# Block 2's output taken by rows in order, with its convolution outputs turned once, and block 3's first rows and weights inside its last steps

## What was changed

The three first convolution outputs, and the fourth after the last job, are transposed once, tile by tile, from PSUM written back in place to SBUF so that 128 neighbouring positions lie together; step i of the output stage then takes rows 128 i to 128 i + 127. Gates and pooled rows come in four quarters of 512 positions, the first before the last job ends, and all reads of them are contiguous. The last job's rows have a place of their own (hy_t2_last) and its gate tile is loaded after them. The split of w_out goes in three portions (weights 0 to 3, 4 and 5, 6 and 7). Four weight tiles of block 3 in place of two are loaded and split in the last steps; rows 0 to 511 of the result are loaded back there, transposed between the matmuls of step 15, and split. Some places in SBUF move. The diff, cut to its core:

```diff
@@ -1777,6 +1777,7 @@
     L.KT, L.AK = view("hy_kt", al(4096), 32, 128), view("hy_ak", al(4096), 32, 128)
     L.KR, L.KI = view("hy_kr", al(4096), 32, 128), view("hy_ki", al(4096), 32, 128)
     L.AD, L.DD, L.T2 = view("hy_ad", al(4096), 32, 128), view("hy_dd", al(4096), 32, 128), view("hy_t2", al(4096), 32, 128)
+    L.T2_last = view("hy_t2_last", c.R0 + 6144, 32, 128)
     L.WX = view("hy_wx", al(4096), 32, 128)
     high = [view(f"hy_dec{4 + q}", al(512), 512) for q in range(4)]
     L.WI = view("hy_wi", al(4096), 32, 128)
...
@@ -1822,6 +1823,7 @@
         if i < 6:
             f("kgen", i + 2)
     f("ainv", 6)
+    f("turns", 7)
     f("ainv", 7)
 
 
...
@@ -1928,8 +1930,8 @@
             e.dma_start(c.GD[4 + i - 3], L.GT).then_inc(*L.y_st[i - 3].up(i - 1))
         b_store(i)
         if i == 7:
-            o2_last_loads(e, c)
-            e.wait_ge(*c.by_dve["ai", 6, 3])
+            hy_last_rows(e, c)
+            break
         if i in (3, 4):
             e.wait_ge(*L.y_st[i - 3][i - 1])
         elif i == 0:
...
@@ -1945,6 +1947,22 @@
             d_load(i + 1)
         if i == 6:
             o2_early_loads(e, c)
+
+
+def hy_last_rows(e, c):
+    L = c.hy
+    hy_b_stored(e, c, 7)
+    rows = L.SH[2].rearrange("b q n -> (b q) n").rearrange("(p m) n -> p m n", m=32)
+    for g in range(4):
+        e.dma_start(L.T2_last[:, 8 * g:8 * g + 8, :], rows[:, 8 * g:8 * g + 8, :]).then_inc(*L.b_ld[g].up(7))
+    e.wait_ge(*L.prod[7, 7])
+    o2_chunk(e, c, 0, "p")
+    e.wait_ge(*c.by_dve["ai", 6, 3])
+    e.dma_start(L.GT[:, :], c.GD[8 + 4 * (JOBS[7][0] + 1) + JOBS[7][1]]).then_inc(*L.g_ld.up(7))
+    e.wait_ge(*L.pe["binv", 7, 7])
+    o2_chunk(e, c, 0, "z1")
+    for k in range(4, 8):
+        o2_weights(e, c, k)
 
 
 def hy_b_store(e, c, i, g, done):
...
@@ -2036,6 +2054,11 @@
                     hy_b_store(e, c, i, g // 2, L.b_st)
         elif name == "db" and i < 6:
             hy_decay(e, c, i + 2, range(8))
+        elif name == "turns":
+            o2_weights_high(e, c, range(0, 4))
+            for q in range(3):
+                u_put_act(e, c, q, range(4))
+            o2_weights_high(e, c, range(4, 6))
 
     hy_phases(phase)
 
...
@@ -2097,6 +2118,8 @@
                 e.wait_ge(*L.pe["ainv", i, jg])
                 to = L.GT if i in (2, 3) else L.U[:, i % 2, :]
                 e.tensor_tensor(to[:, js], c.banks["ai", i, jg][:, :], L.GT[:, js], ALU.mult).then_inc(*c.by_dve.up(("ai", i, jg)))
+        elif name == "turns":
+            o2_weights_low(e, c, range(0, 4))
 
     hy_phases(phase)
 
...
@@ -2187,8 +2210,12 @@
                 p = take_bank(e, c, ("ai", i, jg))
                 for e_ in range(2):
                     n2 = 16 * e_ + 4 * jg
-                    t = e.matmul(p[:, :], L.WAI[:, e_, :], flat(L.T2[:, n2:n2 + 4, :]), start=e_ == 0, stop=e_ == 1)
+                    t = e.matmul(p[:, :], L.WAI[:, e_, :], flat((L.T2_last if i == 7 else L.T2)[:, n2:n2 + 4, :]), start=e_ == 0, stop=e_ == 1)
                 t.then_inc(*L.pe.up(("ainv", i, jg)))
+        elif name == "turns":
+            for q in range(3):
+                for jg in range(4):
+                    u_turn(e, c, q, jg)
 
     hy_phases(phase)
 
...
@@ -2203,108 +2230,159 @@
 def o2_early_loads(e, c):
 
     L, H = c.b2, c.hy
-    e.wait_ge(*H.pe["ks", 7, 7])
-    for k in range(3):
-        o2_weights(e, c, k)
     e.wait_ge(*H.a_st[7, 3])
     for q in range(2):
         e.wait_ge(*H.y_st[q].end())
         e.dma_start(L.UT[0][:, q, :], c.GD[4 + q]).then_inc(*L.u_ld.up(q))
+    e.wait_ge(*H.pe["ks", 7, 7])
+    e.wait_ge(*c.by_dve["kg", 7, 7])
+    for k in range(4):
+        o2_weights(e, c, k)
 
 
 def o2_more_loads(e, c):
 
     L, H = c.b2, c.hy
     e.wait_ge(*H.pe["db", 7, 7])
-    for k in range(3, 6):
-        o2_weights(e, c, k)
-
-
-def o2_last_loads(e, c):
-
-    L, H = c.b2, c.hy
-    e.wait_ge(*H.prod[7, 7])
-    for k in range(6, 8):
-        o2_weights(e, c, k)
-    for q in range(2):
-        e.dma_start(L.ZT[0][:, q, :], c.GD[q]).then_inc(*L.z_ld[0].up(q))
-
-
-def o2_weights_low(e, c):
+    o2_chunk(e, c, 0, "z0")
+
+
+def o2_chunk(e, c, q, part=None):
+
+    L, ts = c.b2, slice(512 * q, 512 * q + 512)
+    for r in range(2):
+        if part in (None, f"z{r}"):
+            e.dma_start(L.ZT[r][:, :, ts], c.GD[2 * r:2 * r + 2, :, ts].rearrange("q p t -> p q t")).then_inc(*L.z_ld[q % 2].up((q, r)))
+    for r in range(2):
+        if part in (None, "p"):
+            e.dma_start(L.YP[r][:, :, ts], c.Y[4 + 2 * r:6 + 2 * r, :, ts].rearrange("q p t -> p q t")).then_inc(*L.yp_ld[q % 2].up((q, r)))
+
+
+def o2_chunk_free(e, c, q):
+    e.wait_ge(*c.b2.o_dve["gate", 4 * q, 0])
+    e.wait_ge(*c.b2.o_act["hi", 4 * q, 1])
+
+
+def o2_weights_low(e, c, some):
     L = c.b2
-    for k in range(8):
+    for k in some:
         e.wait_ge(*c.wo_hi[2, k])
         e.scalar_tensor_tensor(L.WO[k][:, 1024:2048], L.woraw[k][:, 1024:2048], o2_gain(c, k), L.WO[k][:, 0:1024], ALU.mult, ALU.subtract) \
             .then_inc(*c.wo_lo_dve.up((2, k)))
 
 
+def o2_weights_high(e, c, some):
+    L = c.b2
+    for k in some:
+        e.wait_ge(*L.wo_ld[k][k])
+        e.activation(L.WO[k][:, 0:1024], L.woraw[k][:, 1024:2048], ACT.Copy, scale=o2_gain(c, k)).then_inc(*c.wo_hi.up((2, k)))
+
+
+def u_turn(e, c, q, jg):
+    L = c.b2
+    p = take_bank(e, c, ("ut", q, jg))
+    if q < 2:
+        e.wait_ge(*L.u_ld[1])
+    else:
+        e.wait_ge(*c.by_dve["ai", 4 + q, 3 if q == 2 else jg])
+    for j in range(4):
+        t = e.transpose(p[:, j * 128:(j + 1) * 128], L.UT[q // 2][:, q % 2, (4 * jg + j) * 128:(4 * jg + j + 1) * 128], c.ident)
+    t.then_inc(*L.o_pe.up(("ut", q, jg)))
+
+
+def u_put(c, q, jg):
+
+    to = c.b2.UT[q // 2][:, q % 2, :].rearrange("p (n j) -> p j n", j=16)[:, 4 * jg:4 * jg + 4, :]
+    return to, c.banks["ut", q, jg].rearrange("p (j n) -> p j n", j=4)
+
+
+def u_put_act(e, c, q, groups):
+    e.wait_ge(*c.b2.o_pe["ut", q, 3])
+    for jg in groups:
+        to, p = u_put(c, q, jg)
+        e.activation(to, p, ACT.Copy).then_inc(*c.by_act.up(("ut", q, jg)))
+
+
+def u_put_dve(e, c, q, groups):
+    e.wait_ge(*c.b2.o_pe["ut", q, 3])
+    for jg in groups:
+        to, p = u_put(c, q, jg)
+        e.tensor_copy(to, p).then_inc(*c.by_dve.up(("ut", q, jg)))
+
+
 def o2_gain(c, k):
 
     return c.col(("norm_h_g_2", "norm_p_g_2")[k // 4])[:, k % 4:k % 4 + 1]
-
-
-def tile_rows(X, i):
-
-    return X.rearrange("(n j) d -> j n d", j=16)[i]
 
 
 def o2_sp(e, c):
     L, H, A = c.b2, c.hy, c.A
-    e.wait_ge(*H.pe["binv", 7, 7])
-    hy_b_stored(e, c, 7)
-    for r in range(2):
-        for q in range(2):
-            e.dma_start(L.YP[r][:, q, :], c.Y[4 + 2 * r + q]).then_inc(*L.yp_ld[r].up(q))
-    for q in range(2):
-        e.dma_start(L.ZT[1][:, q, :], c.GD[2 + q]).then_inc(*L.z_ld[1].up(q))
+    o2_chunk(e, c, 1)
     e.wait_ge(*c.by_dve["ai", 7, 3])
     e.dma_start(L.pg, A["post_norm_g_2"][0, :].partition_broadcast(128)).then_inc(*L.pg_ld.up(0))
 
     def x_ld(i):
         if i >= 2:
             e.wait_ge(*L.x2_st[i % 2][i - 2])
-        e.dma_start(L.X[:, i % 2, :], tile_rows(c.X1, i)).then_inc(*L.x_ld[i % 2].up(i))
+        e.dma_start(L.X[:, i % 2, :], c.X1[i * 128:(i + 1) * 128, :]).then_inc(*L.x_ld[i % 2].up(i))
 
     for i in range(2):
         x_ld(i)
     for i in range(16):
+        if i in (0, 4):
+            o2_chunk_free(e, c, i // 4)
+            o2_chunk(e, c, i // 4 + 2)
+        if i == 15:
+            b3_first_loads(e, c)
         e.wait_ge(*L.o_pool[i])
-        e.dma_start(tile_rows(c.X2, i), L.X[:, i % 2, :]).then_inc(*L.x2_st[i % 2].up(i))
+        e.dma_start(c.X2[i * 128:(i + 1) * 128, :], L.X[:, i % 2, :]).then_inc(*L.x2_st[i % 2].up(i))
         if i + 2 < 16:
             x_ld(i + 2)
-        if i == 13:
-            e.wait_ge(*L.o_pe["turn", 15])
-            e.wait_ge(*c.by_dve["turn2", 15])
+        if i == 12:
+            e.wait_ge(*L.o_dve["gate", 15, 1])
+            e.wait_ge(*L.o_dve["lo", 15, 2])
+            e.wait_ge(*L.o_act["sq", 15, 2])
             for n in range(2):
                 w3_load(e, c, n)
+            for r in range(2):
+                e.wait_ge(*L.x2_st[r][2 + r])
+            for n in range(4):
+                x2_load(e, c, n)
+            for n in range(2, 4):
+                w3_load(e, c, n)
+
+
+def b3_first_loads(e, c):
+    L, A = c.b3, c.A
+    e.wait_ge(*c.b2.o_pe[15, 1])
+    for i, a in enumerate((3584, 1024)):
+        e.dma_start(L.vb[:, i, :], A["b_in_3"][0, a:a + 512].partition_broadcast(128)).then_inc(*L.pr_ld.up(("vb", i)))
+    e.dma_start(L.reset, A["k_reset"][0, :].partition_broadcast(128)).then_inc(*L.c_ld.up("reset"))
 
 
 def o2_act(e, c):
     L = c.b2
-    for k in range(8):
-        e.wait_ge(*L.wo_ld[k][k])
-        e.activation(L.WO[k][:, 0:1024], L.woraw[k][:, 1024:2048], ACT.Copy, scale=o2_gain(c, k)).then_inc(*c.wo_hi.up((2, k)))
 
     def pooled(i, part):
         b = i % 2
         if part == "hi":
```

(159 more changed lines are left out.)

## What the kernel has to compute

```python
def hybrid_layer(x, ...):                       # block 2
    ...
    for o in range(HYENA_ORDER):
        y = gates[o] * fft_conv(y, k_f[:, o], hyena_d[o])
    y_h = rms_norm_2(y * jax.nn.silu(z_h), norm_h_g)
    y_p = rms_norm_2(multiscale_pool(u_p, pool_w, pool_scale) * jax.nn.silu(z_p), norm_p_g)
    out = jnp.einsum('blk,kd->bld', jnp.concatenate([y_h, y_p], axis=-1), w_out)
    return x + rms_norm_2(out, post_g)
```

## The kernel as it stood

| what | value |
|---|---|
| time, median of 3 runs | 4561.35 us (4556.19 to 4565.02) |
| the profiled execution's own time | 4560.75 us |
| its span | 4558.9 us |
| TensorE matmul busy | 4255.9 us (93%) |
| VectorE busy | 2695.0 us (59%) |
| ScalarE busy | 1808.8 us (40%) |
| GpSimd busy | 654.2 us (14%) |
| share of TensorE in the chain that ended last | 81% |
| first matmul of the output stage | 2697.3 us |
| last matmul of the output stage | 2890.0 us |

### Profiler output for the unedited kernel

How to read it: one execution, slowest core, us unless ns; L and a number is a source line. 1 busy time by engine, 2 the same in 40 slices (tenths; PEclk the granted TensorE clock), 3 DMA queues, 4 the chain that set the end, 5 groups by cost and what they waited for, 6 DMA issues and landing times.

```text
span 4558.9 us, 62157 instructions
## 1 busy us (share of the span) xinstructions
PE 4255.9 (93%) x24340; PEld 3457.5 (76%) x24372; DVE 2695.0 (59%) x4207; ACT 1808.8 (40%) x3435; POOL 654.2 (14%) x305
## 2 busy tenths in 40 slices
PE   7999999999899989999899979888999999899689
PEld 4888888889788877788677758767887777777467
DVE  5688888871566533044467667466354564376665
ACT  5111111111566631122466547455353453266453
POOL 2111111110333311111022112322000000000111
PEclk9999999999999999999999989999999999999789
DMA  4111111122544421111589862577664655654653
GB/s 170 51 51 51 51 51 51 51 72 91 188 131 128 129 92 49 65 59 63 188 259 290 272 255 93 177 226 257 221 206 166 198 185 169 205 188 150 207 188 129
DMA packets 515372, 663.95 MB, mean 146 GB/s; under 512 B 60348, under 2 KB 407296, under 8 KB 491658
## 3 DMA queue, kind: packets, MB, share of 16 engines
q1 hardware_dynamic: 466046, 576.89, 38.8%
q10 hardware_dynamic: 49036, 83.09, 4.9%
HBM read 442.24 MB, written 217.65 MB: 145 GB/s over the span
## 4 chain that ended last, share of the span: by engine, by line
PE 81%; DMA 6%; DVE 5%; SPq 3%; ACT 3%; issue 2%; POOL 1%; ACTq 0%; DVEq 0%; POOLq 0%
PE ps L226 10%; PE ps L227 10%; PE ps L228 10%; PE ps L3624 3%; PE ps L3625 3%; PE ps L3626 3%; PE ps L251 3%; PE ps L252 3%; PE ps L253 3%; PE ps L3744 2%; DMA w_split_tiles<-w 1%; PE ps L3713 1%; PE ps L239 1%; PE ps L240 1%; PE ps L241 1%
## 5 line engine op out<-in xcount | busy, mean ns | idle before, releaser
L226 PE MATMUL ps<-hh,wsplit 128*128 128x512 f32 x2048 | 821.7, 401 | 8.2 <-DVE hl L1376 4.2
L227 PE MATMUL ps<-hl,wsplit 128*128 128x512 f32 x2048 | 809.7, 395 | 0.0
L228 PE MATMUL ps<-hh,wsplit 128*128 128x512 f32 x2048 | 808.6, 395 | 0.0
L952 DVE SCALAR_TENSOR_TENSOR conv_acc<-conv_in,pcol,conv_acc 128x1024 f32<-128x1024 f32 x480 | 687.4, 1432 | 14.8
L226 PEld LDWEIGHTS ps<-hh,wsplit 128*128 128x128 f32 x2048 | 387.1, 189 | 102.3 <-issue 7.4
L227 PEld LDWEIGHTS ps<-hl,wsplit 128*128 128x128 f32 x2048 | 390.8, 191 | 91.7 <-issue 4.3
L228 PEld LDWEIGHTS ps<-hh,wsplit 128*128 128x128 f32 x2048 | 389.3, 190 | 89.3
L218 POOL TENSOR_TENSOR wsplit<-wraw,wsplit 128x1024 fp32r<-128x1024 f32 x72 | 204.9, 2856 | 1341.1 <-ACT wsplit L213 1341.1
L3624 PE MATMUL ps<-h_hi,w 128*128 128x512 f32 x896 | 374.9, 418 | 4.4 <-DVE h_lo L3422 4.4
L3625 PE MATMUL ps<-h_lo,w 128*128 128x512 f32 x896 | 357.7, 399 | 0.0
L3626 PE MATMUL ps<-h_hi,w 128*128 128x512 f32 x896 | 356.3, 398 | 0.0
(11 more groups left out here) (389 smaller groups left out, 8871.4 us busy)
## 6 DMA issues: line engine op xcount, KB each, us to landing
w<-w_split_tiles SPq DMA_DIRECT2D x108, 1024.0 KB, 5.4
wraw<-in_w_in SPq DMA_DIRECT2D x72, 512.0 KB, 3.8
w_split_tiles<-w SPq DMA_DIRECT2D x36, 1024.0 KB, 6.5
sh<-hy_ak ACTq DMA_DIRECT2D x48, 512.0 KB, 3.9
g_tiles<-b_ost SPq DMA_DIRECT2D x80, 256.0 KB, 5.5
w_raw<-in_w_in SPq DMA_DIRECT2D x36, 512.0 KB, 4.3
wo_raw<-in_w_out SPq DMA_DIRECT2D x32, 512.0 KB, 5.5
sh<-hy_ad ACTq DMA_DIRECT2D x32, 512.0 KB, 9.5
```

Of the source, the lines that this page charges most:

```text
L226: e.matmul(p[:, :], wh, c.HH[tb][:, k, :], start=k == 0, stop=False)
L227: e.matmul(p[:, :], wh, c.HL[tb][:, k, :], start=False, stop=False)
L228: t = e.matmul(p[:, :], wl, c.HH[tb][:, k, :], start=False, stop=k == 7)
L952: e.scalar_tensor_tensor(v, a[:, h * 1024 + j:(h + 1) * 1024 + j], c.convw(j, ch), v, ALU.mult, ALU.add) \
```

## Measured

New time over old: 0.9963, so close to no change.

| what | before | after |
|---|---|---|
| time, median of 10 runs each | 4562.66 us | 4545.27 us |
| ratio, with its 95% interval | | 0.9963 (0.9955 to 0.9972) |
| own time of the profiled execution | 4560.75 us | 4549.45 us |
| its span | 4558.9 us | 4547.6 us |
| first matmul of the output stage | 2697.3 us | 2690.6 us |

The change takes 17.4 us off (4562.66 - 4545.27); 29 were forecast. The profiled execution of after is the slowest of its ten, and at 2600 us, ahead of the output stage, it already runs 1.7 us later than the one of before (median over the same VectorE and ScalarE instructions in both). From here on, L and a number is a line of the kernel whose rows are shown.

The account below looks back on a forecast made before the run. The prediction took TensorE to bound the kernel over the span, but not at the output stage's seams. Its terms, 5 + 8 + 16 = 29 us off 4561.35, gave 4532 us, range 4516 to 4548.

Parts of the forecast that it names:

- The way out: Between the output stage's last matmul and block 3's first: the 25.4 us nearly vanish; 16 us kept, 8 to 22.
- The way in: Ahead of the output stage's step 0: about 6 MB fewer loads stand ahead; gain 5 us, 2 to 10.
- The steps: Inside the output stage: 15 steps lose four transposes each, 60 times 0.158, about 8 us.
- The way to slower: Step 0 delayed 10 us, step 15 stalls on GpSimd, block 3's late loads; about 4572 us, slower chance 0.03.

## Afterwards

### Why the time fell by 17 us, and what the prediction got right and wrong

The kernel got faster mainly because TensorE idles less ahead of the output stage (6.7 us of waits there and not 20.2) and no longer transposes inside its steps. With the new way out of the stage undone and only these two parts kept, the kernel took 15.1 us off (4561.36 to 4546.29 us), nearly all of the 17.4 us of the whole change (4562.66 to 4545.27 us). The way out, which had looked like the largest term, gave about 2 us or nothing. How the 15.1 us divide between the two parts is read from the traces alone; no run has one without the other.

Below, a lead is how much earlier an event of a profile comes than in the profile of before, once the small difference between the two profiles at 2600 us, ahead of the output stage, is taken out.

- **Direction and time.** Faster was forecast, by 29 us, at 4532 us; the measured 4545.27 us lies in the range of 4516 to 4548, near its slow end. The sum was too large because of one term, the way out. The misses of the other two cancel, which is luck: they were put at 5 + 8 = 13 us and brought a lead of 13.7.
- **The way in, put at 5 us, within 2 to 10: the mechanism was right, the size low.** In the traces the stage's first matmul has a lead of 8.4 us. TensorE's 13 us idle stretch took in the transposes of three of the four outputs, and the last job's final product began at 2675.84 us and not at 2679. The strided write-back had been put at 0.6 to 1.3 us; it took 1.07 us on ScalarE and 1.03 on VectorE. Not foreseen was the clock: behind the idle stretch that product had taken 9.56 us, at a granted clock of 0.65 in its first 7 us, and behind the transposes it took 7.11 us, at 1.00.
- **The steps, put at 8 us: right in kind, mis-sized.** The forecast priced 60 transposes at their busy time of 0.158 us each. That product is 9.5 us and not about 8, and the price was wrong too: from start to start a step went from 11.94 to 11.60 us, so four transposes had cost 0.34 us and not 0.63. All steps together brought 5.2 us.
- **The way out, put at 16 us, within 8 to 22: this step failed.** The 25.4 us between the stage's last matmul and block 3's first did vanish, and the transposes and the wait for VectorE behind GpSimd's splits came as described, with 6.6 us of wait in step 15. What failed is the sentence that block 3's transfers follow its own matmuls and would shift along. They did so before: in the 75 us behind the last rows' store SyncE waited 8.1 us for TensorE's matmuls, and 8.7 us with the way out undone. In the changed kernel it doesn't wait for TensorE at all there. TensorE enters block 3 while SyncE still waits for the last rows, which are stored at 2900.8 us, as late as before (2900.5), since step 15 had grown by the transposes and the wait. SyncE's row of weight stores, bias loads and the next weight load starts from there. That weight load, through ScalarE and VectorE, ends TensorE's wait at the attention bias; in the changed kernel and all four variants that end moved with SyncE's first bias load, to within 0.4 us. So a lead of 26.3 us at block 3's first matmul was 14.9 us behind that wait. With the way out undone the lead was 13.6 us at the first matmul and still 13.6 behind the same wait: block 3 took nothing back.
- **Two runs change one link of that chain each.** With GpSimd's two splits moved behind the sum of step 14 the last store came 4.6 us earlier, the lead behind the bias wait was 21.6 us, and the kernel took 4537.58 us, 23.8 off. With the weight stores put ahead of the last store the bias loads began at 2931.8 us and not at 2942.8, that lead was 24.1 us, and the kernel took 4539.3 us, 22.1 off. Both moves together took 24.7 us off, less than the sum of the gains. These three medians are of four runs each. Against the changed kernel either move alone is barely clear of the noise; both together are clear of it.
- **The way to slower** named step 15's stall and transfers that start only after the last store. Both were real; they ate most of one gain of three, and step 0 was not late. The fault was to give this mechanism to the unlikely side and not to the central sum.
- **What stays open.** A lead behind the bias wait is not the gain at the end. The changed kernel's profile has a lead of 14.9 us there and ends 13.0 us ahead, where the medians say 17.4; with both moves it is 27.7, then 29.6, where the medians say 24.7. What the later parts of the kernel add or take was not traced.

### What to carry to other kernels

When a stage's first work is pulled ahead of the last stage's end, ask of every engine and queue, not only of the busiest, when it enters the new stage: here the queue that stores and loads block 3's weights entered at the old time, behind the last rows' store, and took back 11.4 of 26.3 us of lead. A term for the removal of pipelined instructions is read from the spacing of starts with and without them, not from their busy time. Small work placed on an idle engine (GpSimd's two weight splits) can still stand ahead of the one result that everything waits for; moving it behind that result cost two lines and took the gain from 17.4 to 23.8 us.
